# A decoder trunk on eight cores: rstd and the inverse norm in PSUM banks, and the first mean's product behind the taps of tile 4

**Profile.** How to read it: one execution, slowest core, us unless ns; L and a number is a source line. 1 busy time by engine, 2 the same in 40 slices (tenths; PEclk the granted TensorE clock), 3 DMA queues, 4 the chain that set the end, 5 groups by cost and what they waited for, 6 DMA issues and landing times.

```text
span 353.8 us, 6015 instructions; the slowest of 8 cores (350.0 to 353.8 us)
## 1 busy us (share of the span) xinstructions
PE 336.9 (95%) x2444; PEld 275.1 (78%) x2444; DVE 187.3 (53%) x298; ACT 149.8 (42%) x254; POOL 82.4 (23%) x92
## 2 busy tenths in 40 slices
PE   1999998898999999999999999999999999999995
PEld 1998887676999999999999999999949733333331
DVE  1574788233566899889887757566147500101000
ACT  2642433143645666666765363635046712211000
POOL 0143235634100586433446000101020000000000
PEclk9999999899999999999999999999999999999999
DMA  7969966756999999975996748384999999999992
GB/s 153 344 178 199 257 206 187 190 152 184 299 344 344 345 342 342 381 245 183 252 360 232 257 157 308 133 333 133 307 330 341 339 349 349 337 351 350 340 346 80
DMA packets 20091, 96.06 MB, mean 271 GB/s; under 512 B 2352, under 2 KB 8416, under 8 KB 9312
## 3 DMA queue, kind: packets, MB, share of 16 engines
q1 hardware_dynamic: 18256, 94.23, 80.6%
q10 hardware_dynamic: 1776, 1.42, 1.9%
q0 software_dynamic: 32, 0.02, 0.0%
HBM read 91.78 MB, written 0.29 MB: 260 GB/s over the span
## 4 chain that ended last, share of the span: by engine, by line
PE 73%; DMA 13%; DVE 5%; issue 3%; ACT 3%; SPq 1%; POOL 0%; ACTq 0%; DVEq 0%; POOLq 0%
PE bank L451 30%; PE bank L453 13%; DMA w_raw<-in_w_all 11%; PE bank L467 11%; PE bank L428 10%; PE bank L479 3%; DMA w_raw_in_hi<-in_w_all 2%; ACT w_hi L736 2%; DVE gate_scaled L993 1%; DVE w_lo L952 1%; PE bank L674 1%; SPq L363 1%; PE bank L651 1%; PE bank L680 1%; DVE rstd L983 0%
## 5 line engine op out<-in xcount | busy, mean ns | idle before, releaser
L952 DVE TENSOR_TENSOR w_lo<-w_raw,w_hi 128x1024 fp32r<-128x1024 f32 x74 | 92.2, 1274 | 29.6 <-ACT w_hi L736 29.5
L736 ACT ACTIVATE w_hi<-w_raw 128x2048 fp32r<-128x2048 f32 x37 | 70.7, 1910 | 21.0 <-PE bank L453 17.3
L451 PE MATMUL bank<-operand,w_hi 128*128 128x384 f32 x256 | 73.8, 362 | 0.0
L451 PE MATMUL bank<-hidden,w_hi 128*128 128x384 f32 x256 | 73.5, 360 | 0.0
L453 PE MATMUL bank<-hidden,w_lo 128*128 128x192 f32 x256 | 64.3, 251 | 0.0
L453 PE MATMUL bank<-operand,w_lo 128*128 128x192 f32 x256 | 63.9, 250 | 0.0
L453 PEld LDWEIGHTS bank<-hidden,w_lo 128*128 128x128 f32 x256 | 49.0, 191 | 0.0
L453 PEld LDWEIGHTS bank<-operand,w_lo 128*128 128x128 f32 x256 | 48.8, 191 | 0.0
L451 PEld LDWEIGHTS bank<-hidden,w_hi 128*128 128x128 f32 x256 | 48.1, 188 | 0.0
L451 PEld LDWEIGHTS bank<-operand,w_hi 128*128 128x128 f32 x256 | 48.0, 187 | 0.0
L1246 POOL TENSOR_TENSOR hidden<-relu_squared,hidden 128x192 fp32r<-128x192 f32 x32 | 32.7, 1032 | 59.4 <-ACT hidden L809 59.4
(11 more groups left out here) (197 smaller groups left out, 413.2 us busy)
## 6 DMA issues: line engine op xcount, KB each, us to landing
w_raw<-in_w_all SPq DMA_DIRECT2D x68, 1024.0 KB, 11.8
w_raw_in_lo<-in_w_all SPq DMA_DIRECT2D x7, 1024.0 KB, 17.7
w_raw_in_hi<-in_w_all SPq DMA_DIRECT2D x7, 1024.0 KB, 15.2
stack<-glu SPq DMA_DIRECT2D x30, 110.0 KB, 3.6
w_raw_in_residual<-in_w_all SPq DMA_DIRECT2D x2, 1024.0 KB, 22.9
w_raw_in_hi<-in_w_all SPq DMA_DIRECT2D x4, 256.0 KB, 7.1
residual<-in_x_t SPq DMA_DIRECT2D x4, 222.0 KB, 7.0
squares<-bias_scratch ACTq DMA_DIRECT2D x2, 384.0 KB, 8.5
```

The lines of the kernel that those rows point to most:

```text
L451: pe.matmul(bank[:, 0:2 * width], wh[:, kk, js], operand.rearrange("p h t -> p (h t)"), start=start, stop=False)
L736: act.activation(hi_of(c)[:], raw(c)[:], ACT.Copy).then_inc(w_hi_done, 1)
L952: ins = dve.tensor_tensor(out=lo_of(c)[:, cols], in0=raw(c)[:, cols], in1=hi_of(c)[:, cols].bitcast(F32), op=ALU.subtract)
```

**Old kernel.**

| | before |
|---|---|
| time, median of 3 | 355.66 us (355.2 to 356.83) |
| profiled execution: time / span of its slowest core | 355.63 us / 353.8 us (core 1) |
| spans of cores 0 to 7 | 350.0, 353.8, 352.3, 350.4, 352.8, 352.6, 352.7, 352.7 us |
| TensorE / VectorE / ScalarE / GpSimd busy | 95% / 53% / 42% / 23% |
| DMA | 96.06 MB, mean 271 GB/s |

**Computes.**

```python
def conformer_conv(x, norm_g, w_in, b_in, dw, dw_b, ln_g, ln_b, w_out, b_out):
    h = rms_norm(x, norm_g)
    u = h @ w_in + b_in
    a, gate = jnp.split(u, 2, axis=-1)
    u = a * jax.nn.sigmoid(gate)
    u = lax.conv_general_dilated(...) + dw_b       # 31 taps, depthwise, causal
    u = jax.nn.silu(layer_norm(u, ln_g, ln_b))
    return u @ w_out + b_out
```

**Change tried.** R is still computed in SBUF and is then copied to a PSUM bank (PS[7]); from tile 3 on VectorE's multiplications read it there. The inverse norm of the layer norm is written to a PSUM bank (PS[5]) by the reciprocal itself and read there. TensorE's product for the first mean goes behind the taps of tile 4 instead of ahead of them, and VectorE's conv_tile(4) moves from the end of tile 6 to the middle of tile 7, between its gate and its value.

```diff
@@ -286,7 +286,7 @@
         w_split = [sem(f"w_split{s}") for s in range(SPLIT_RING)]
         tile_mm = sem("tile_mm")
         ac_done, a_hi, a_lo, sq_done = sem("ac_done"), sem("a_hi"), sem("a_lo"), sem("sq_done")
-        stat_mm, root_done, r_done, r_inv = sem("stat_mm"), sem("root_done"), sem("r_done"), sem("r_inv")
+        stat_mm, root_done, r_done, r_in_bank = sem("stat_mm"), sem("root_done"), sem("r_done"), sem("r_in_bank")
         dve_step, pool_step = sem("dve_step"), sem("pool_step")
         sq_pair, sq_sum = sem("sq_pair"), sem("sq_sum")
         bias_mm, rows_done, rows_out, bias_in, bias_done = (sem("bias_mm"), sem("rows_done"), sem("rows_out"),
@@ -520,12 +520,12 @@
                 if m == 1:
                     pe.wait_ge(bias_landed, 32)
                     pe.matmul(PS[6][0:HEADS, 0:WINDOW], RELB[:], OHOT[:], start=True, stop=True).then_inc(bias_mm, 1)
+                if m >= LAG:
+                    conv_taps(m - LAG)
                 if m == LN_FIRST + LAG:
                     pe.wait_ge(first_sum, LN_FIRST - 1)
                     pe.wait_ge(rows_done, 1)
                     pe.matmul(PS[6][:, 0:W], ONES, YA[:], start=True, stop=True).then_inc(mean_mm, 1)
-                if m >= LAG:
-                    conv_taps(m - LAG)
 
             def rest_sum(m):
                 pe.wait_ge(yc_done, m + 1)
@@ -982,21 +982,25 @@
             dve.wait_ge(root_done, 1)
             step(dve, dve.reciprocal(R[:], R[:]))
             dve.sem_inc(r_done, 1)
+            dve.tensor_copy(PS[7][:, 0:WU], R[:]).then_inc(r_in_bank, 1)
 
             def scaled(m, j, dst, right, right_done, done):
                 bank = PS[2 * (m % 2) + 1 - j]
                 if m < PLAIN_IN:
                     dve.tensor_tensor(out=dst[:], in0=bank[:, 0:WU], in1=R[:], op=ALU.mult).then_inc(done, 1)
                     return
+                dve.wait_ge(r_in_bank, 1)
                 dve.wait_ge(right_done, m - PLAIN_IN + 1)
                 step(dve, dve.tensor_tensor(out=dst[:], in0=bank[:, 0:WU], in1=right[:], op=ALU.add))
-                dve.tensor_tensor(out=dst[:], in0=dst[:], in1=R[:], op=ALU.mult).then_inc(done, 1)
+                dve.tensor_tensor(out=dst[:], in0=PS[7][:, 0:WU], in1=dst[:], op=ALU.mult).then_inc(done, 1)
 
             def gated(m):
                 dve.wait_ge(tile_mm, 2 * m + 1 if m else 2)
                 if m:
                     dve.wait_ge(gate_done, m)
                 scaled(m, 0, TG, CG, gate_right, gate_scaled)
+                if m == LN_FIRST + LAG + 1:
+                    conv_tile(LN_FIRST)
                 dve.wait_ge(tile_mm, 2 * m + 2)
                 if m:
                     dve.wait_ge(u_done, m)
@@ -1033,7 +1037,7 @@
                                     PS[6][0:HEADS, 0:WINDOW]).then_inc(rows_done, 1)
                 if m in SPLIT_AT:
                     lo_of_chunk(SPLIT_AT[m])
-                if m >= LAG:
+                if m >= LAG and m - LAG != LN_FIRST:
                     conv_tile(m - LAG)
             conv_tile(KT - 2)
             conv_tile(KT - 1)
@@ -1042,10 +1046,10 @@
             dve.scalar_tensor_tensor(out=Z[:, 0:W], in0=PS[7][:, 0:W], scalar=1.0 / D, in1=DM2[:],
                                      op0=ALU.mult, op1=ALU.subtract).then_inc(rl_root, 1)
             dve.wait_ge(rl_root, 2)
-            step(dve, dve.reciprocal(RL[:], RL[:]))
+            step(dve, dve.reciprocal(PS[5][:, 0:W], RL[:]))
             for m in range(KT):
                 dve.wait_ge(yd_done, m + 1)
-                dve.tensor_tensor(out=Y[:, m, :], in0=Y[:, m, :], in1=RL[:], op=ALU.mult).then_inc(yn_done, 1)
+                dve.tensor_tensor(out=Y[:, m, :], in0=PS[5][:, 0:W], in1=Y[:, m, :], op=ALU.mult).then_inc(yn_done, 1)
 
             for k in range(KT):
                 bank = PS[k % 4]
```

**Effect.** Change in run time: -0.61%.

The median after is 354.44 us (14 runs), against 356.62 us for the kernel before in the same sessions: a ratio of 0.9939 with a 95% interval of 0.9922 to 0.9956, so 0.6% faster, about 2.2 us. The medians take in some runs in which one die ran at a lower granted clock; the ratio leaves those out.

What follows compares the result with a forecast made beforehand. TensorE was taken to bound the convolution stage. Core 7, slowest at about 352.3 us after 1.5 us off the maximum, a few tenths from shorter waits, and 1.8 us of execution time above span led to 353.8 us, 8 in 10 between 352.0 and 355.7.

Steps and rivals of the forecast that it cites:

- TensorE's wait for the sum of the first four tiles: Convolution stage, before tile 6's mean product: TensorE waits for GpSimd's first_sum; removing this takes 1.5 us off the slowest core.
- shorter waits ahead of the last taps: End of the convolution stage: shorter TensorE waits ahead of the last stack, a few tenths of a us more.
- That the moved product removes the wait: With tile 4's taps ahead of the mean's product, the sum is ready before TensorE asks; core 1 saves 2.33 us standing.
- That the wait costs more than its length on one core: Core 1's clock falls after the wait: about 0.5 us more on the product, 1.1 us on taps, near 4 us together.
- That the operands in PSUM count for nothing: VectorE's multiplication beside GpSimd's diagonals (1.63 us against 0.39 us alone) shortens, but TensorE never waits for it: nothing counted.
- That the inverse norm in PSUM is worth nothing: Layer norm: the first product after the inverse norm waits on a chain of unchanged length, so nothing counted.
- The way by which it could have become slower: Later mean, subtraction and diagonals put VectorE's tile 4 inside the gate path, delaying the last stack: about 357 us; slower 0.08.
- That each core would end at a given time: Core 1 to about 349.8 us, cores 4 to 6 to about 351.3 us, core 7, the slowest, to about 352.3 us.

**Why the prediction was right on the time and wrong on two of its parts.**

The forecast was 353.8 us, 0.5% below the median of before. It had two terms: 1.5 us for TensorE's wait for the sum of the first four tiles, and a few tenths for shorter waits ahead of the last taps. Measured was a ratio of 0.9939, 0.6% faster.

**The main cause.** TensorE no longer stops ahead of the first mean's product. On the eight cores the time from its first product of tile 3 to its first product of tile 7 was 32.7 to 36.3 us before (mean 33.66) and is 32.03 us after on all of them. That is 1.6 us of the 1.7 us by which the time from tile 3 to the first output product fell (54.05 to 52.32 us, mean), against about 2.2 us in the measured time. The metric takes the slowest core, and the largest loss, 4.3 us, was on one core, so it gains more than the mean does. When the whole change was run again beside the kernel before, the mean span of all cores was 352.3 us before (20 runs) and 351.0 us with it (6 runs), and the mean span of each run's slowest core 354.8 and 352.6 us. So 1.3 us were gained on the mean core and 2.2 us on the slowest. Before, the slowest core had a mean granted clock of 0.995 or less in 13 of the 20, and with the change in none of the 6. That fits a slowest core that is often the one with the long wait and the low clock behind it; only one execution before has a trace.

**Where the wait came from** the forecast did not ask. ScalarE stood 1.55 to 3.63 us for a weight chunk at 32 to 35 us, and TensorE's wait some 28 us later was that less 1.2 us, on each of the eight cores (0.35 to 2.42 us). So the wait's length is the lateness that the loop told of below did not catch up.

**That the moved product removes the wait** was right. With the move alone the kernel took 355.23 us, ratio 0.9953, and no core waited.

**That the wait costs more than its length on one core** was right: about 2.4 us of standing, then the granted clock at 0.50 during the product and at 0.69 during the taps. After a wait of 2.1 us on another core of another run the same stretches show 0.50 and 0.70; behind a 1.4 us wait the clock stayed at 1.00 and product and taps took 3.26 us in place of 4.82 us. So the low clock added 1.6 us; 0.50 is the lower level, 1.2 of 2.4 GHz.

**That the operands in PSUM count for nothing, since TensorE never waits for VectorE's multiplication**, was wrong, and is the step that failed. The direct wait indeed did not exist, but the multiplication stood in a loop that set when the sum was ready: ScalarE makes a chunk's high part, VectorE the low part, then GpSimd's diagonals and VectorE's gate collide, then the sigmoid, then ScalarE's next chunk. The loop's step was 7.25 us with rstd in SBUF and 6.0 us with it in PSUM; the multiplication fell from 1.63 to 0.39 us, by 1.24 us, which is the whole difference. TensorE takes about 7.9 us for a tile with its taps (32.03 us less the mean's 0.3 us, over 4). A loop that starts late catches up 0.7 us a tile with the long step, and 1.9 us with the short one. With both operands in PSUM and the product in its old place, the kernel took 354.83 us, ratio 0.9951: the wait was gone on six cores of eight, on one of them though the chunk had come 3.39 us late. It cannot have been early weights alone: with rstd in SBUF and the product in its old place, each of the 15 cores in two profiles whose chunk was over 1.3 us late had the wait. So the two halves of the change are largely two cures of one wait, each worth almost 0.5% alone and 0.6 to 0.7% together.

The Trainium skill, SBUF — State Buffer, section "Who interferes with whom", says that a VectorE instruction with two SBUF inputs contends with a GpSimd instruction that reads SBUF, and that one with at most one SBUF input, outside the 2-port modes, does not. The traces agree: with both inputs in SBUF the multiplication took 1.63 us beside the diagonals (1.39 us where it began later) and 0.39 us without them, and with one input in PSUM 0.39 us beside them.

**That the inverse norm in PSUM is worth nothing** was right: alone it gave a ratio of 1.0001, though its eight multiplications fell from 0.545 to 0.35 us. TensorE needs 0.66 us for a tile's pair of output products there (two at 0.33 us), more than either.

**The way by which it could have become slower** (later mean, later diagonals, later last stack) exists but was priced too high. With the move alone, GpSimd's last diagonals ran into tile 7's gate, whose multiplication took 1.39 us, and the way from tile 7 to the output was 20.74 us, 0.35 us more than before. The operands in PSUM take that back: 20.2 to 20.3 us with both. This is the second, smaller gain, 0.5 us by the traces against the move alone. The forecast's few tenths for shorter waits ahead of the last taps came out in size (20.39 us before, 20.2 to 20.3 us after), but not by its way: the moved product alone made that wait longer, and it was the operands in PSUM, counted at nothing, that shortened it.

**That each core would end at a given time** (core 1 at 349.8, cores 4 to 6 at 351.3, core 7 at 352.3 us) was wrong in kind: which core waits longest differs from run to run. Core 6 ended last after, at 353.4 us, and core 1 at 351.6 us. Tile 3 starts anywhere between 31.2 and 35.1 us, as the first weights land, and the last part, from the first product of the attention's operand (operand_kvq) on, takes 97.2 to 99.9 us, in kernels of either kind. That the total came out right is in part luck. The forecast was built from the core ends of one execution, with the slowest at about 352 us after; the profiled execution after ended at 353.4 us, only 0.4 us below the one before.

**What to carry to other kernels.**

Before writing off a slow instruction as hidden, follow what it delays through the other engines: here 1.2 us a tile on VectorE kept a loop of ScalarE, VectorE and GpSimd from catching up with a late weight chunk, and the lateness reached TensorE some 28 us later. Compare the step of such a loop (7.25 us) with that of the engine that is the limit (7.9 us): the difference is all that it can catch up. When two engines collide on SBUF operands, an operand that every tile reads again can be kept in a PSUM bank, if a bank is free for that long. And where two changes cure the same wait, time each alone: the sum of their gains is not the gain of both.

**What the runs showed of the hardware that was not expected.**

A VectorE instruction that meets a GpSimd one ends right behind it rather than running more slowly throughout: before, the diagonals ended at 62.28 us and the multiplication, 0.39 us alone, began at 60.90 and ended at 62.53 us; with the move alone it began later under the diagonals, took 1.39 us in place of 1.63 us, and again ended 0.26 us behind them (68.75 and 68.49 us).

It is not always VectorE that loses time. In the whole change, three small additions of GpSimd took 2.12 us beside a VectorE instruction with two SBUF inputs that kept its 0.45 us; with the move alone they took 1.93 us and VectorE's took 0.65 us.

In the six profiles TensorE ran at the lower clock behind six stops between products, of 1.89, 2.14, 2.19, 2.38, 2.40 and 2.42 us, from at once to 1.4 us after the stop. Two of these are waits for the sum (2.14 and 2.42 us); the others are waits for weights before 20 us, two of them in the kernel after (granted clock 0.53 and 0.50 behind them), which the change does not touch. Behind stops of 1.72, 1.80 and 1.81 us the clock stayed at 1.00.
